# Expert stage of a two-layer encoder: two wide column chunks per expert instead of seven narrow ones

## Chip, cores and metric

One core of one Trainium2 chip. The metric is the device time of one execution in microseconds, from runs of the whole kernel; lower is better.

## Reference

The input is 256 tokens of width 1024, in fp32, and goes through two layers. Each layer has a latent attention (6 heads) with multi-scale pooling, then a channel mixer. The mixer of layer 0 is a dense SwiGLU of width 2816. The mixer of layer 1 is a top-2-of-8 expert SwiGLU of width 3584, and it is where the change is:

```python
def swiglu(h, w_gate, w_up, w_down):
    return (jax.nn.silu(h @ w_gate) * (h @ w_up)) @ w_down
...
    for e in range(N_EXPERTS):
        out = out + combine[..., e:e + 1] * swiglu(h, w_gate[e], w_up[e], w_down[e])
```

`w_gate` and `w_up` of an expert are 1024 x 3584, `w_down` is 3584 x 1024, all fp32: 44.04 MB an expert and 352.3 MB for the eight. Each weight is read once.

## The kernel before

**Visits.** After attention, dense mixer, attention and routing, eight visits follow, one an expert, in an order computed on the chip. A visit gathers the tokens of its expert into slots by a matmul with a selection matrix (`gather`, L1801): 64 main slots, and in five of the eight visits 32 extra slots beside them. Those five are called wide here; by turn order (0, 7, 1, 2, 6, 3, 4, 5) the visits go wide, narrow, wide, wide, narrow, wide, wide, narrow. At the end of a visit `scatter` (L1825) multiplies the expert's sums back to token positions and DVE adds them to `facc` (L1404).

**Matmuls.** The slots are the stationary operand and the weights stream past. With 64 slots a matmul takes half of the array's columns, so two of them (`j` = 0, 1) run side by side on different weight columns; with 32 slots four do. Everything is fp32, and the profile lists two records per matmul instruction, so 32 records of L1864 are 8 k-blocks x 2 `j` x 2.

**Before, a visit has seven chunks** of 512 columns. In each: gate and up of the extra slots (`gate_up_extra`, L1844), down of the extra slots for the chunk before (`down_extra`, L1879), gate and up of the main slots (`gate_up_main`, L1864), down of the main slots for the chunk before (`down_main`, L1895), then `turn_acts`: two transposes of the main activations (L1907) and one of the extra ones (L1911). ACT computes silu (L949, L956), DVE multiplies by up (L1381, L1389), ACT copies the transposed activations out of PSUM (L962, `aT_turned`). Gate and up of a chunk share a bank, 256 columns each for a `j`.

**Loads.** SP issues all weights in the order in which PE takes them, into a ring of 14 slots of 1 MiB (`RING_E`). A piece of gate and up is two k-blocks x 512 columns of both matrices in two DMAs (`load_pair`, L567): runs of 2 KB in HBM and in SBUF. A piece of down is two k-blocks of 128 rows, one row of 4 KB per partition and DMA (`load_down`, L576). A slot is loaded again once both `j` have used its piece (`wait_used`, L453).

**What sets the order.** Each engine's program is written out by hand. PE's order within a visit is `expert`; SP waits in order, so a piece that is not free holds every later one.

## Time and profile before

| | us |
|---|---|
| median of 3 runs | 1329.07 (1328.12 to 1330.23) |
| the profiled execution's own time | 1333.19 |
| its span, first to last instruction | 1331.4 |
| PE busy | 1253.5 (94%) |
| DVE busy | 327.4 (25%) |
| ACT busy | 274.4 (21%) |

The chain of work that ended last is 82% PE and 6% DMA by the profile. The mean granted clock of PE is 0.976 of full speed. The profile shows 224 DMAs of 512 KB each for gate, up and down of the experts.

### The profile page before, as it was taken

To read this page: it belongs to the slowest core of one execution; us is meant where nothing else is said; L and a number is where in the kernel's file an instruction comes from. 1 tells how busy PE (TensorE), PEld (TensorE's weight loads), DVE (VectorE), ACT (ScalarE), POOL (GpSimd) and SP (SyncE) were. 2 spreads that over 40 slices of the span, in tenths; PEclk is the share of its full clock that TensorE was granted. 3 is DMA by queue.
4 is the path that set the end of the run, shared out by engine and by line. 5 is a ranking of instruction groups with operands and counts; after the bars stand their busy time and mean duration, and the time that the engine had idled before them with its cause. 6 is when DMAs were issued, how large, how long until landed. Compare 5 with 4: busy or idle time off the path is not lost.

```text
span 1331.4 us, 21131 instructions
## 1 busy us (share of the span) xinstructions
PE 1253.5 (94%) x8477; PEld 675.0 (51%) x8477; DVE 327.4 (25%) x577; ACT 274.4 (21%) x496; POOL 40.2 (3%) x74
## 2 busy tenths in 40 slices
PE   5999999998997999998899999999989999999994
PEld 4887888886975344342344444434323444443321
DVE  3686555538664000110010011001001001100102
ACT  3475444436541000100000010000000001000101
POOL 2200000003100000000000000000000000000000
PEclk9999999999997999999899999999979999999997
DMA  8527555543384999999999999999999999999993
GB/s 296 178 64 253 202 184 186 184 169 101 136 312 167 350 348 380 394 394 394 394 394 394 393 393 387 352 392 394 394 393 394 393 393 394 382 352 388 393 394 153
DMA packets 189954, 419.74 MB, mean 315 GB/s; under 512 B 12256, under 2 KB 35056, under 8 KB 189856
## 3 DMA queue, kind: packets, MB, share of 16 engines
q1 hardware_dynamic: 187744, 412.07, 83.2%
q0 software_dynamic: 2112, 6.33, 1.5%
q8 instruction: 66, 1.08, 0.3%
q14 instruction: 32, 0.26, 0.1%
HBM read 417.30 MB, written 1.05 MB: 314 GB/s over the span
## 4 chain that ended last, share of the span: by engine, by line
PE 82%; DMA 6%; SPq 6%; ACT 3%; DVE 2%; issue 1%; DVEq 0%; ACTq 0%
PE bank L1864 25%; PE bank L1895 12%; PE bank L1844 9%; PE bank L1478 8%; PE bank L1482 7%; PE bank L1481 7%; PE bank L1879 5%; SPq L567 4%; DMA ring<-in_w_down_e 3%; PE bank L1801 2%; PE bank L1825 2%; DMA ring<-in_w_up_e 2%; SPq L576 1%; DMA raw<-in_w_in 1%; PE bank L1907 1%
## 5 line engine op out<-in xcount | busy, mean ns | idle before, releaser
L1864 PE MATMUL bank<-ring,xT 128*64 128x512 f32 x1792 | 401.4, 600 | 3.3 <-DMA ring<-in_w_up_e 3.2
L1864 PEld LDWEIGHTS bank<-ring,xT 128*64 128x64 f32 x1792 | 124.2, 138 | 255.0 <-issue 246.8
L1895 PE MATMUL bank<-ring,aT_turned 128*64 128x512 f32 x896 | 203.1, 593 | 6.2 <-DMA ring<-in_w_down_e 6.2
L1389 DVE TENSOR_TENSOR acts_main<-sg_main,bank 128x256 f32<-128x256 f32 x56 | 23.6, 422 | 501.6 <-ACT sg_main L956 501.6
L1844 PE MATMUL bank<-ring,xT 128*32 128x256 f32 x2240 | 133.9, 390 | 8.0 <-DMA ring<-in_w_up_e 8.0
L1895 PEld LDWEIGHTS bank<-ring,aT_turned 128*64 128x64 f32 x896 | 63.8, 137 | 136.2 <-issue 128.1
L956 ACT ACTIVATE sg_main<-bank 128x256 f32<-128x256 f32 x56 | 21.5, 384 | 466.4 <-PE bank L1864 466.4
L1844 PEld LDWEIGHTS bank<-ring,xT 128*32 128x32 f32 x2240 | 69.5, 111 | 65.0 <-issue 13.0
L1879 PE MATMUL bank<-ring,aT_turned 128*32 128x256 f32 x1120 | 69.1, 387 | 7.6 <-DMA ring<-in_w_down_e 5.9
L1478 PE MATMUL bank<-hi,eT_hi 128*128 128x512 f32 x176 | 70.4, 400 | 1.7 <-DVE eT_lo L1245 1.7
L1482 PE MATMUL bank<-hi,eT_lo 128*128 128x512 f32 x176 | 68.8, 391 | 0.0
L1481 PE MATMUL bank<-lo,eT_hi 128*128 128x512 f32 x176 | 68.7, 390 | 0.0
L962 ACT COPY aT_turned<-bank 128x384 f32<-128x384 f32 (+1 forms) x56 | 24.6, 439 | 170.7 <-PE bank L1911 104.1
L1381 DVE TENSOR_TENSOR acts_extra<-sg_extra,bank 128x128 f32<-128x128 f32 x35 | 10.1, 288 | 198.4 <-ACT sg_extra L949 198.4
L1215 DVE TENSOR_TENSOR lo<-raw,hi 128x2048 fp32r<-128x2048 f32 x22 | 50.2, 2291 | 24.7 <-ACT hi L862 24.7
L1208 DVE TENSOR_TENSOR piece_lo<-raw,piece_hi 128x1920 fp32r<-128x1920 f32 (+3 forms) x24 | 50.3, 2112 | 14.0 <-ACT piece_hi L741 13.9
L1879 PEld LDWEIGHTS bank<-ring,aT_turned 128*32 128x32 f32 x1120 | 36.2, 111 | 33.5 <-issue 4.9
L741 ACT CAST piece_hi<-raw 128x1920 fp32r<-128x1920 f32 (+3 forms) x24 | 41.5, 1754 | 14.6 <-DMA raw<-in_w_in 11.6
L862 ACT CAST hi<-raw 128x2048 fp32r<-128x2048 f32 x22 | 41.9, 1909 | 0.0
L949 ACT ACTIVATE sg_extra<-bank 128x128 f32<-128x128 f32 x35 | 9.7, 278 | 148.0 <-PE bank L1844 148.0
L1404 DVE TENSOR_TENSOR facc<-facc,bank 128x512 f32<-128x512 f32 x32 | 22.0, 688 | 72.1 <-PE bank L1825 72.1
L1478 PE MATMUL bank<-piece_hi,hT_hi 128*128 128x480 f32 x64 | 27.9, 435 | 10.1 <-DVE hT_lo L1082 7.4
(231 smaller groups left out, 1310.4 us busy)
## 6 DMA issues: line engine op xcount, KB each, us to landing
ring<-in_w_gate_e SPq DMA_DIRECT2D x224, 512.0 KB, 10.4
ring<-in_w_up_e SPq DMA_DIRECT2D x224, 512.0 KB, 11.5
ring<-in_w_down_e SPq DMA_DIRECT2D x224, 512.0 KB, 10.6
raw<-in_w_gate_d SPq DMA_DIRECT2D x11, 1024.0 KB, 5.2
raw<-in_w_up_d SPq DMA_DIRECT2D x11, 1024.0 KB, 7.8
raw<-in_w_down_d SPq DMA_DIRECT2D x11, 1024.0 KB, 8.0
raw<-in_w_out SPq DMA_DIRECT2D x8, 1024.0 KB, 4.8
raw<-in_w_in SPq DMA_DIRECT2D x8, 960.0 KB, 10.3
```

Of the source, the lines that this page charges most:

```text
L567: sp.dma_start(ring[s][:, :].rearrange("p (k w n) -> p k w n", k=2, w=2)[:, :, j, :], src[0, ts(e, 1), 2 * i * P:2 * (i + 1) * P, c * EC:( ...
L741: copy(piece_hi[i][:, words], slot(i % RING)[:, words]).then_inc(piece_rounded, 1)
L862: copy(half_gu(hi, s, i), half_gu(raw, s, i)).then_inc(gu_hi, 1)
L1208: V_.tensor_tensor(piece_lo[i][:, words], slot(i % RING)[:, words], f32v(piece_hi[i][:, words]), ALU.subtract)\
L1215: V_.tensor_tensor(lo[:, a:a + SLOT], raw[:, a:a + SLOT], f32v(hi[:, a:a + SLOT]), ALU.subtract)\
L1478: first = mm(dst, a_hi, b_hi, start=start, stop=False)
L1481: mm(dst, a_hi, b_lo, start=False, stop=False)
L1482: return mm(dst, a_lo, b_hi, start=False, stop=stop)
L1844: last = mm(A_EXTRA[j * EXTRA:(j + 1) * EXTRA, 0:2 * GWIDE].rearrange("p (a n) -> p a n", a=2), xt[:, k, MAIN:CAP], pair[:, :, j * GWIDE:( ...
L1864: last = mm(A_MAIN[j * MAIN:(j + 1) * MAIN, :].rearrange("p (a n) -> p a n", a=2), xt[:, k, 0:MAIN], pair[:, :, j * GROW:(j + 1) * GROW], ...
L1879: last = mm(D_EXTRA[j * EXTRA:(j + 1) * EXTRA, 0:256], aT_turned[:, GROW + k * EXTRA:GROW + (k + 1) * EXTRA], ring[s][:, a:a + 256], start ...
L1895: last = mm(D_MAIN[j * MAIN:(j + 1) * MAIN, :], aT_turned[:, (k % 2) * P + (k // 2) * MAIN:(k % 2) * P + (k // 2 + 1) * MAIN], ring[s][:, ...
```

## The change

Each visit now has two chunks, of 2048 and 1536 columns. Within a chunk all of gate comes first, then all of up. A gate or up piece is one k-block of 128 rows x the chunk's columns in one DMA (runs of 8 KB, or 6 KB in the second chunk). A down piece is still 1 MiB, in one DMA: each partition takes two adjacent rows of 4 KB (one run of 8 KB), out of the 8 (or 6) adjacent rows that belong to it in a half of the chunk. The ring has 18 slots instead of 14.

Because down's rows are now spread over the partitions with a stride of 8 or 6, the activation columns must be taken in the same order. The main slots get it from the transposes: these load their 128 stationary columns with a stride of 4 (3) elements from `acts_main`. The extra slots' gate and up matmuls (`project`) read the weights with a stride: runs of 4 elements of every 8 in the first chunk, 3 of every 6 in the second, written to consecutive columns of PSUM. Gate and up have banks of their own, 512 (384) columns wide; gather and scatter share the gate banks, and the transposes write into the up banks. In PE's order the first four k-blocks of gate come before the transposes of the chunk before, the last four after them, then down of the chunk before (in two halves), then up in three parts with gather, scatter and the transposes of the gates between them. Down waits for the transposed activations in SBUF as before. The loops for overflowing experts, which do not run with these inputs, are changed in the same way.

Core of the diff:

```diff
-EC = 512
-ECN = D_FFE // EC
+CHUNKS = (2048, 1536)
+ECN = len(CHUNKS)
...
+DOWN = tuple(f // (2 * P) for f in CHUNKS)
...
-RING_E = (0, 1, 6, 7, 12, 13, 15, 16, 14, 2, 8, 3, 9, 4)
+RING_E = (0, 1, 6, 7, 12, 13, 15, 16, 14, 2, 8, 3, 9, 4, 10, 5, 11, 17)
...
-    A_MAIN, A_EXTRA, D_MAIN, D_EXTRA, B_TURN, B_PG = bank[0], bank[1], bank[4], bank[5], bank[2], bank[3]
-    B_PAIR = (bank[6], bank[7])
+    G_MAIN, G_EXTRA, U_MAIN, U_EXTRA = (bank[0], bank[1]), bank[2], (bank[3], bank[4]), bank[5]
+    D_MAIN, D_EXTRA = bank[6], bank[7]
+    B_PAIR, B_PG = G_MAIN, G_EXTRA
...
-            def load_pair(x, e, c, i):
-                s, _, q = gu_piece(x, c, i)
-                ring_free(x, q)
-                for j, src in enumerate((w_gate_e, w_up_e)):
-                    sp.dma_start(ring[s][:, :].rearrange("p (k w n) -> p k w n", k=2, w=2)[:, :, j, :],
-                                 src[0, ts(e, 1), 2 * i * P:2 * (i + 1) * P, c * EC:(c + 1) * EC]
-                                 .rearrange("a (k p) n -> p (a k) n", p=P)).then_inc(weights_loaded[s], 16)
-
-                for k in range(2):
-                    first = c * EC + (2 * i + k) * P
-                    sp.dma_start(ring[s][:, k * D:(k + 1) * D],
-                                 w_down_e[0, ts(e, 1), first:first + P, :].rearrange("a p n -> p (a n)"))\
...
+            def load_rows(x, e, kind, c):
+                src = {"gate": w_gate_e, "up": w_up_e}[kind]
+                a, n = sum(CHUNKS[0:c]), CHUNKS[c]
+                for k in range(KD):
+                    q = piece_no(x, kind, c, k)
+                    ring_free(x, q)
+                    s = slot_of(x, q)
+                    sp.dma_start(ring[s][:, 0:n], src[0, ts(e, 1), k * P:(k + 1) * P, a:a + n].rearrange("a p n -> p (a n)"))\
+                        .then_inc(weights_loaded[s], 16)
+
+            def load_down(x, e, c):
+                for i in range(DOWN[c]):
+                    q = piece_no(x, "down", c, i)
+                    ring_free(x, q)
+                    s = slot_of(x, q)
+                    half, rows = CHUNKS[c] // 2, CHUNKS[c] // (2 * P)
+                    first, r = sum(CHUNKS[0:c]) + (2 * i // rows) * half, 2 * i % rows
+                    sp.dma_start(ring[s][:, :],
+                                 w_down_e[0, ts(e, 1), first:first + half, :]
+                                 .rearrange("a (p r) n -> p (a r n)", p=P)[:, r * D:(r + 2) * D])\
...
+            def silu(x, c):
+                w = CHUNKS[c] // 4
+                if wide(x):
+                    m = wide_before(x) * ECN + c
+                    act.wait_ge(extra_full, m * 8 + 4)
+                    activation(acts_extra[:, 0:w], G_EXTRA[:, 0:w], ACT.Silu).then_inc(extra_silu, 1)
+                wait_used(act, x, piece_no(x, "gate", c, KD - 1))
+                activation(acts_main[:, 0:w], G_MAIN[0][:, 0:w], ACT.Silu)
+                activation(acts_main[:, w:2 * w], G_MAIN[1][:, 0:w], ACT.Silu).then_inc(main_silu, 1)
...
+            def gate_up_product(x, c):
+                w = CHUNKS[c] // 4
+                if wide(x):
+                    m = wide_before(x) * ECN + c
+                    dve.wait_ge(extra_silu, m + 1)
+                    dve.wait_ge(extra_full, m * 8 + 8)
+                    V_.tensor_tensor(acts_extra[:, 0:w], acts_extra[:, 0:w], U_EXTRA[:, 0:w], ALU.mult).then_inc(extra_gated, 1)
+                dve.wait_ge(main_silu, chunks_before(x) + c + 1)
+                wait_used(dve, x, piece_no(x, "up", c, KD - 1))
+                V_.tensor_tensor(acts_main[:, 0:w], acts_main[:, 0:w], U_MAIN[0][:, 0:w], ALU.mult)
+                V_.tensor_tensor(acts_main[:, w:2 * w], acts_main[:, w:2 * w], U_MAIN[1][:, 0:w], ALU.mult).then_inc(main_gated, 1)
...
+            def project(x, kind, c, ks):
 
                 xt = xT[x % 2 if isinstance(x, int) else 0]
-                m = wide_before(x) * ECN + c
-                if c == 0:
-                    pe.wait_ge(xT_front, x + 1)
-                if not (isinstance(m, int) and m == 0):
-                    pe.wait_ge(extra_gated, m)
-                for k in range(KD):
-                    s, loaded, _ = gu_piece(x, c, k // 2)
-                    if k % 2 == 0:
-                        pe.wait_ge(weights_loaded[s], loaded)
-                    if c == 0 and k == 4:
-                        pe.wait_ge(xT_back, x + 1)
-                    pair = ring[s][:, (k % 2) * 2 * EC:(k % 2 + 1) * 2 * EC].rearrange("p (a n) -> p a n", a=2)
-                    for j in range(4):
-                        last = mm(A_EXTRA[j * EXTRA:(j + 1) * EXTRA, 0:2 * GWIDE].rearrange("p (a n) -> p a n", a=2),
-                                  xt[:, k, MAIN:CAP], pair[:, :, j * GWIDE:(j + 1) * GWIDE], start=(k == 0), stop=(k == KD - 1))
-                        if k == KD - 1:
-                            last.then_inc(extra_full, 1)
-
-            def gate_up_main(x, c):
-
-                xt = xT[x % 2 if isinstance(x, int) else 0]
-                n = chunks_before(x) + c
-                if c == 0:
-                    pe.wait_ge(xT_front, x + 1)
-                    pe.wait_ge(xT_back, x + 1)
-                if not (isinstance(n, int) and n == 0):
-                    pe.wait_ge(main_gated, n)
-                for k in range(KD):
-                    s, loaded, _ = gu_piece(x, c, k // 2)
-                    if k % 2 == 0:
-                        pe.wait_ge(weights_loaded[s], loaded)
-                    pair = ring[s][:, (k % 2) * 2 * EC:(k % 2 + 1) * 2 * EC].rearrange("p (a n) -> p a n", a=2)
-                    for j in range(2):
-                        last = mm(A_MAIN[j * MAIN:(j + 1) * MAIN, :].rearrange("p (a n) -> p a n", a=2),
-                                  xt[:, k, 0:MAIN], pair[:, :, j * GROW:(j + 1) * GROW], start=(k == 0), stop=(k == KD - 1))
-                        if k % 2:
-                            last.then_inc(weights_used[j], 1)
-
-            def down_extra(x, c):
+                main, extra = (G_MAIN, G_EXTRA) if kind == "gate" else (U_MAIN, U_EXTRA)
+                w, rows = CHUNKS[c] // 4, CHUNKS[c] // (2 * P)
+                if wide(x):
+                    for k in ks:
+                        piece = weights_of(x, piece_no(x, kind, c, k))
+                        for j in range(4):
+                            of_j = piece[:, (j // 2) * 2 * w:(j // 2 + 1) * 2 * w].rearrange("k (p r) -> k p r", r=rows)
+                            last = mm(extra[j * EXTRA:(j + 1) * EXTRA, 0:w].rearrange("s (p r) -> s p r", p=P),
+                                      xt[:, k, MAIN:CAP], of_j[:, :, (j % 2) * rows // 2:(j % 2 + 1) * rows // 2],
+                                      start=(k == 0), stop=(k == KD - 1))
+                            if k == KD - 1:
+                                last.then_inc(extra_full, 1)
+                for k in ks:
+                    piece = weights_of(x, piece_no(x, kind, c, k))
+                    for s in range(2):
+                        for j in range(2):
+                            last = mm(main[s][j * MAIN:(j + 1) * MAIN, 0:w], xt[:, k, 0:MAIN],
+                                      piece[:, (2 * j + s) * w:(2 * j + s + 1) * w], start=(k == 0), stop=(k == KD - 1))
+                            if s:
+                                last.then_inc(weights_used[j], 1)
...
+            def sum_down(x, c):
+
                 pe.wait_ge(aT_turned_ready, chunks_before(x) + c + 1)
                 if c == 0 and not (isinstance(x, int) and x == 0):
-                    pe.wait_ge(y_extra_ready, wide_before(x))
-                for k in range(4):
-                    s, loaded, _ = d_piece(x, c, k // 2)
-                    if k % 2 == 0:
-                        pe.wait_ge(weights_loaded[s], loaded)
...
+                each = CHUNKS[c] // 4 // P
+                main = acts_main[:, 0:2 * each * P].rearrange("s (p r) -> s r p", p=P)
+                extra = acts_extra[:, 0:each * P].rearrange("s (p r) -> s r p", p=P)
+                for s in range(2):
+                    for b in range(each):
+                        last = nc.tensor.transpose(U_MAIN[s][:, b * P:(b + 1) * P], main[:, s * each + b, :], ident[:, :])
                 if wide(x):
-                    m = wide_before(x) * ECN + c
-                    pe.wait_ge(extra_gated, m + 1)
-                    last = nc.tensor.transpose(B_TURN[:, GROW:GROW + P], acts_extra[:, :], ident[:, :])
+                    pe.wait_ge(extra_gated, wide_before(x) * ECN + c + 1)
+                    for b in range(each):
+                        last = nc.tensor.transpose(U_EXTRA[:, b * P:(b + 1) * P], extra[:, b, :], ident[:, :])
...
+                    n = chunks_before(x) + c
+                    before = (x, 0) if c else (x - 1, 1) if not alone and x else None
+                    if c == 0:
+                        pe.wait_ge(xT_front, x + 1)
+                        pe.wait_ge(xT_back, x + 1)
+                        if not (isinstance(x, int) and x == 0):
+                            pe.wait_ge(pgT_ready, x)
+                            pe.wait_ge(added, x * 4 if alone else (x - 1) * 4)
+                    else:
+                        pe.wait_ge(main_silu, n)
+                        if wide(x):
+                            pe.wait_ge(extra_silu, wide_before(x) * ECN + 1)
+                        if not alone and x < EXPERTS - 1:
+                            pe.wait_ge(xT_front, x + 2)
+                            pe.wait_ge(xT_back, x + 2)
+                        if not alone and x:
+                            pe.wait_ge(added, (x - 1) * 4 + 2)
+                    project(x, "gate", c, FIRST_K)
                     if before is not None:
-                        down_main(*before)
-                    turn_acts(x, c)
-                    if c in (1, 2) and not alone and x:
-                        scatter(x - 1, c - 1)
-                    if c == 3 and not alone and x < EXPERTS - 1:
-                        if x:
-                            pe.wait_ge(added, x * 4)
+                        turn_acts(*before)
+                    project(x, "gate", c, SECOND_K)
+                    if before is not None:
+                        sum_down(*before)
+                    elif not (isinstance(x, int) and x == 0):
+                        pe.wait_ge(aT_turned_ready, n)
+                    project(x, "up", c, FIRST_K)
+                    pe.wait_ge(main_silu, n + 1)
+                    if c == 0 and not alone and x < EXPERTS - 1:
                         gather(x + 1)
-                    if c == 4:
+                    if c and not alone and x:
+                        scatter(x - 1, 1)
+                    project(x, "up", c, SECOND_K[0:2])
+                    if c == 0 and not alone and x:
+                        if x < EXPERTS - 1:
+                            pe.wait_ge(xT_front, x + 2)
+                            pe.wait_ge(xT_back, x + 2)
+                        scatter(x - 1, 0)
+                    if c:
                         turn_gates(x)
+                    project(x, "up", c, SECOND_K[2:])
                 if alone or x == EXPERTS - 1:
-                    if wide(x):
-                        down_extra(x, ECN - 1)
-                    down_main(x, ECN - 1)
+                    turn_acts(x, 1)
+                    sum_down(x, 1)
```

## Rows read from the trace of the kernel before

**Rows 1.** The page: what the DMA engines moved, in 40 slices of the span.

```profile
GB/s 296 178 64 253 202 184 186 184 169 101 136 312 167 350 348 380 394 394 394 394 394 394 393 393 387 352 392 394 394 393 394 393 393 394 382 352 388 393 394 153
```

**Rows 2.** Windows: us, PE, PEld, DVE, ACT, POOL busy, PEclk, DMA share, GB/s.

```profile
422.96:1312.40 889.44, 863.23 (x6492) 344.97 (x6491) 76.69 (x197) 69.45 (x176) 0.00 (x0) 0.99 1.01 381
909.00:1005.00 96.00, 88.17 (x509) 31.93 (x507) 6.00 (x15) 7.11 (x18) 0.00 (x0) 0.93 1.04 394
1045.34:1166.27 120.93, 120.93 (x1074) 51.97 (x1073) 10.93 (x27) 9.90 (x25) 0.00 (x0) 1.00 1.04 390
1312.40:1331.40 19.00, 5.76 (x8) 1.84 (x8) 8.01 (x10) 5.42 (x10) 0.00 (x0) 0.60 0.15 58
```

**Rows 3.** The chain that ended last, expert stage: start us, us, what.

```profile
756.63 3.59 PE bank L1844 x64
760.22 1.73 PE bank L1879 x32
761.95 7.02 PE bank L1864 x32
768.96 3.43 PE bank L1895 x16
772.88 3.59 PE bank L1844 x64
...
880.04 7.02 PE bank L1864 x32
...
890.86 7.02 PE bank L1864 x32
...
1009.03 1.91 PE bank L1825 x4
...
1045.34 3.55 PE bank L1801 x32
...
1166.27 3.52 PE bank L1801 x32
```

**Rows 4.** Windows while gate and up pieces land (948), and while down pieces land.

```profile
948.00:952.00 4.00, 4.00 (x20) 1.21 (x16) 0.42 (x1) 0.39 (x1) 0.00 (x0) 1.00 1.05 386
958.00:960.00 2.00, 1.52 (x8) 0.29 (x4) 0.00 (x0) 0.35 (x1) 0.00 (x0) 1.00 1.04 414
972.00:976.00 4.00, 3.23 (x26) 0.89 (x20) 0.16 (x1) 0.28 (x1) 0.00 (x0) 0.50 1.03 409
```

**Rows 5.** Lines, shapes apart: count, busy us, mean ns, idle before.

```profile
L1844 PE MATMUL bank<-ring,xT 128*32 128x256 f32 x2240 | 133.9, 390 | 8.0 <-DMA ring<-in_w_up_e 8.0
...
L1481 PE MATMUL bank<-lo,eT_hi 128*128 128x512 f32 x176 | 68.7, 390 | 0.0
...
L1389 DVE TENSOR_TENSOR acts_main<-sg_main,bank 128x256 f32<-128x256 f32 x56 | 23.6, 422 | 501.6 <-ACT sg_main L956 501.6
L1404 DVE TENSOR_TENSOR facc<-facc,bank 128x512 f32<-128x512 f32 x32 | 22.0, 688 | 72.1 <-PE bank L1825 72.1
...
L962 ACT COPY aT_turned<-bank 128x384 f32<-128x384 f32 x35 | 16.8, 479 | 104.2 <-PE bank L1911 104.1
...
L1907 PEld LDWEIGHTS bank<-ident,acts_main 128*128 128x128 f32 x112 | 11.3, 140 | 46.5 <-issue 44.6 <-DVE acts_main L1389 1.9
...
L1481 PE MATMUL bank<-piece_lo,cT_hi 128*128 128x384 f32 x16 | 5.4, 335 | 0.0
```

**Rows 6.** Timeline of SP's DMA queue around the start of the expert stage.

```profile
400.26 1.18 SPq L567 DMA_DIRECT2D ring<-in_w_up_e  x1
428.60 2.52 SPq L576 DMA_DIRECT2D ring<-in_w_down_e  x4
```

**Rows 7.** Timeline of PE at the end of the expert stage.

```profile
1310.44 1.94 PE L1895 MATMUL bank<-ring,aT_turned 128*64 128x512 f32 x8 [0.45 <-DMA ring<-in_w_down_e]
1313.72 1.98 PE L1825 MATMUL bank<-y,pgT 64*128 64x512 f32 x4 [1.34 <-ACT y L970]
1316.48 3.78 PE L1825 MATMUL bank<-y,pgT 64*128 64x512 f32 x4 [0.78 <-DVE facc L1404]
```

More of the change, by code:

```diff
@@ L29 @@
 DCH = D_FF // FC
-EC = 512
-ECN = D_FFE // EC
+CHUNKS = (2048, 1536)
+ECN = len(CHUNKS)
+assert sum(CHUNKS) == D_FFE
 MAIN, EXTRA = 64, 32
@@ L906, in unit @@
                     if not (first and t == 0):
[L907 removed]
+                        silu_dense(u, t, rs["x", t])
                 def loaded_gu(c, s):
```

258 lines of the change are left out of this document (122 added, 136 removed).

## The prediction

> **What bounds the kernel now.** I read the 40 slices of the page first. From the fifteenth slice on, the DMA engines move 380 to 394 GB/s, with dips to 352 and 382 [rows 1]. That is the expert stage. In windows it lasts 889.4 us, from PE's first expert matmul at 422.96 to the end of its last down at 1312.4, and PE is busy for 863 us of it [rows 2]. So two resources are nearly full, and I had to ask which one ends last in each kind of visit.
>
> The chain answers it. In a wide visit PE runs without a gap: 3.59 + 1.73 + 7.02 + 3.43 us for the four groups of a chunk, 0.48 for the transposes, next chunk 16.25 us after the last (756.63 to 772.88) [rows 3]. A chunk's 6 MiB need 6.29 MB / 394 GB/s = 15.97 us, so PE is the slower by a hair. In a narrow visit a chunk takes PE only 10.82 us (880.04 to 890.86) [rows 3]; there DMA is the bound, PE waits, and its clock falls: 0.93 granted in the window 909 to 1005 with 394 GB/s throughout [rows 2].
>
> PE's own work in the stage, without waits: a wide visit is 120.93 us from gather to gather (1045.34 to 1166.27), fully busy at clock 1.00 [rows 2, 3]. A narrow one is 7 x 10.82 = 75.7, plus a gather 3.55 and two scatters of 1.91, 83.1 us [rows 3]. Five and three make 604.7 + 249.3; the first gather lies before 422.96 and the last scatter behind 1312.4, so 3.55 and 3.82 come off: **846.6 us**. The other 42.8 of the 889.4 are waits for weights and the half clock after them. They are what the change can win.
>
> **The loads.** While pieces of gate and up land (2 KB runs) the window shows 386 GB/s, while down lands (4 KB runs) 409 to 414 [rows 4]. For one of 16 engines that is 84.9 ns for 2 KB and, at 410, 159.8 ns for 4 KB: about 10 ns fixed and 74.9 for each 2 KB. Carried on (an estimate), 8 KB take 309.6 ns and 6 KB 234.7: 423 and 419 GB/s, 422 over a visit. An expert's 44.04 MB then take 104.4 us instead of 111.8. No row has an HBM run of 8 KB from these weights, so the bounds are 386 (the runs bring nothing) and 423; I take 422, as both rows lie on the rising line. The number of DMAs falls from 672 to 368, which SP does not feel.
>
> **Does DMA keep ahead of PE?** Five wide visits of some 122.6 us (below) against 104.4: there DMA waits for PE. In a narrow visit PE takes 83.1, DMA 104.4, a deficit of 21.3. The lead is the ring: 18 slots, of which PE holds up to 4 (a half of gate or up is read by the extra slots first, then released k-block by k-block), so 14 x 2.49 = 34.8 us. Before, the whole chunk's four pieces and two of down were held out of 14, and the ring was dry in each narrow visit. Every narrow visit now starts after a wide one with the ring full, ends with 13 us in hand, and a wide one refills it (+18.2). It starts full too: now SP issues the fourteenth piece at 400.26 and is blocked until 428.60 [rows 6], room enough for four more. So PE never waits for weights, and the stage becomes **PE's own work**.
>
> **What happens to PE's work.**
> - Columns streamed are the same. A main group of 512 columns is 3.43 / 4 = 0.858 us (both `j`); 32-slot groups of 256 columns take 1.73 / 4 = 0.433, twice that for 512 [rows 3]. A 384-column matmul is 55 ns shorter than one of 512 (335 against 390) [rows 5], by its columns alone. The transposes stay 147 in all.
> - Changes between 32, 64 and 128 array columns: 64 records of L1844 take 3.59 us where twice the 32 of L1879 make 3.46, and 32 of L1864 take 7.02 where twice L1895 makes 6.86 [rows 3]. A change of width costs at most 0.13 to 0.16 us. A wide visit goes from 21 to 34 of them (17 a chunk), a narrow one from 14 to 12. 13 x 5 x 0.13 = **+8.5 us**. The Trainium skill, page TensorEngine Tiling (Array Packing), section Key Properties, speaks against this order: "Changing tiling mode (not just tile) drains the TensorE". The trace agrees that a change costs something; by the rule alone the sum would grow too, without a size.
> - Strided weights of the extra slots, and strided stationary loads for the transposes: no row has either. The nearest are L1844, whose 256 columns come in two runs of 128, at no price beyond the width change [rows 3], and L1907's load of 140 ns [rows 5]. The lower bound is nothing, the upper one doubles both (all of a run fetched for half of it). I take nothing and keep the upper ends as rivals.
> - Waits that are new. PE waits for the product before the transposes: two multiplies, 0.69 us each at 512 columns by L1404 [rows 5], some 2 with the extra one, under four k-blocks of gate (8 x 0.858 = 6.9 us, 5.2 in the second chunk). It waits for the copies out of PSUM, up to three of about 0.6 (L962 takes 0.48 for 384) [rows 5], under the next four. Silu runs under down, 10 us or more. The copies behind gather and the adds behind scatter (2 x 0.69) have two k-blocks, 2.6 us at least. DVE and ACT queue nothing longer ahead of them, so all cost nothing; without that cover each would cost its 1.5 to 2 us, 16 times.
> - The last visit has no cover: product 2 x 0.555 (between 0.42 and 0.69), copies 2 x 0.48 [rows 5], some signals: **+2.6**.
> - The tail stays, except that the second scatter, 3.78 us at half clock against 1.98 for the first, follows dense work: **-1.8** of 19.0 [rows 2, 7].
>
> **Sum.** 846.6 + 8.5 + 2.6 = 857.7; 422.96 + 857.7 = 1280.7; with 17.2 of tail the span is 1297.9 against 1331.4, a gain of 33.5. The profiled execution's own time is 1333.19, 1.8 over its span; the median of the runs, 1329.07, is 4.1 under it. From the median: **1295.6 us**.
>
> **Rivals.**
> - **Long runs move no faster.** At 394 GB/s a narrow visit lacks 111.8 - 83.1 = 28.7 us of a lead of 14 x 2.66 = 37.3, and a wide one gives back 10.8. Visit by visit the lead goes 37, 9, 19, 30, 1, 12, 23, then 5 short. At 386 the two last narrow visits fall short by 6.5 and 13.8. 1301 to 1320 with some half clock. For it: no 8 KB row. Against: two rates that rise with the run.
> - **Only the 3-of-6 reads pay.** The second chunk's runs are 3 elements at steps of 6 and start at odd places, the first chunk's are 4 at steps of 8, all alike. Its share is 3/7 of 7 x 3.59 = 25.1 us a wide visit [rows 3], 53.8 in all. At a factor 1.5 that is +27: 1322; at 2, 1349; from 1.62 on the gain is gone. The Trainium skill, SBUF — State Buffer, section Door 1: The DMA port swizzle, says that SBUF has lines of 16 bytes and that an access crossing to a new line pays, full speed needing two hits a line. By that rule the first chunk is free and the second, with one single hit in each 48 bytes, may pay; no run here shows it.
> - **Every strided read of the 32-slot matmuls pays (slower).** Both chunks, 5 x 25.1 = 125.5 us of stream with PE as the bound; each per cent is 1.26 us. From 27% on the kernel is slower; at double, 1421. For it: four matmuls stream at once from such runs and no row has fewer than 128 columns in one. Against: two runs cost nothing.
> - **The stationary loads pay.** 147 transposes x 0.14 = 20.6 at double: up to 1316.
> - That the change doesn't do what it says would show as idle PE: a ring that drains because a wait is later than I read it. I put it into the spread of the first case.
>
> **Chances.** Forecast 0.70, slow loads 0.06, 3-of-6 0.12, all strides 0.08, stationary loads 0.04. A difference under 0.2% (2.7 us) can't be told from none here. Slower: 0.08 and a third of the 3-of-6 case, 0.12; within 0.2%: 0.02; faster: 0.86. The range starts at 1285, where the width changes cost nothing (-8.5) and the tail is a little shorter, and reaches to 1326, past slow loads, the stationary ones and a factor of about 1.5 on the 3-of-6 reads. Outside lie all strides, the upper part of the 3-of-6 case and some 0.06 of the first.
>
> **What would show it.** Right: in the expert stage PE busy near 100% at clock 1.00 in narrow visits too; narrow visits of 83 us, wide ones of 122 to 123; windows with 8 KB runs over 415 GB/s wherever SP isn't blocked, and SP blocked for much of a wide visit; hardly any idle time of PE behind a DMA of `ring`. Wrong: 32-slot groups of 512 columns above 0.87 us or of 384 above 0.65; steps between transposes over 0.2 us; PE waiting for `acts_main`, `aT_main` or `xT`; or windows of 394 GB/s with PE idle in narrow visits.

## The result, and the profile after

The changed kernel takes 1313.41 us (median of 4 runs, 1311.88 to 1313.79), the one before 1329.38 beside it (1328.12 to 1330.23): ratio 0.9878, interval 0.9861 to 0.9896. The gain is 16.0 us, where 33.5 was forecast. The profiled execution took 1311.88, with a span of 1310.1, 1.8 less.

The windows of the changed kernel (columns as in [rows 2]) show where PE stands: the whole expert stage, a stretch from one gather start to the next in a narrow and in a wide period, and the tail.

```profile
420.68:1293.17 872.49, 870.18 (x5787) 329.91 (x5787) 67.09 (x146) 55.35 (x113) 0.00 (x0) 1.00 0.96 384
563.27:657.34 94.07, 94.07 (x522) 35.55 (x520) 6.57 (x13) 6.49 (x13) 0.00 (x0) 1.00 1.01 420
657.34:783.02 125.68, 125.68 (x913) 47.16 (x912) 9.51 (x19) 7.86 (x16) 0.00 (x0) 1.00 1.01 404
1293.17:1310.10 16.93, 4.06 (x8) 1.34 (x8) 8.01 (x10) 5.42 (x10) 0.00 (x0) 0.67 0.16 64
```

The stage lasts 872.5 us, against 889.4 in [rows 2]. PE idles for 2.3 of them, where it idled for 26, and the granted clock is 1.00, narrow visits included; before, a narrow stretch had 0.93 [rows 2]. (A period from gather to gather is not one visit's work here: the gather for the next visit lies in the middle of a visit, so a part of the neighbour falls into each. A wide visit followed by another wide one fills a period, 125.7 us. From 783.02 to 991.75 the two periods around a narrow visit, 114.65 and 94.08, hold one wide and one narrow visit, so a narrow visit takes 83.05 us.) PE's waits from 420 to 1300, the first of the tail among them, hold none for a piece of `ring`. All of them (us in total, times, longest us):

```profile
PE bank L1846 <- ACT y L993: 1.3, 1, 1.3
PE bank L1918 <- DVE acts_main L1409: 1.2, 1, 1.2
PE bank L1903 <- ACT aT_main L985: 0.9, 1, 0.9
PE bank L1846 <- DVE facc L1424: 0.8, 1, 0.8
PE bank L1863 <- issue: 0.8, 1, 0.8
```

So the waits of the kernel before are gone and the bound is PE's own work. But that work is longer than forecast. The page's slices of what the DMA engines moved, beside [rows 1]:

```profile
GB/s 301 181 65 276 203 183 180 184 162 95 145 296 282 309 320 397 419 419 420 420 418 419 421 351 303 388 420 419 420 421 419 419 420 347 304 373 420 419 411 37
```

They lie at 418 to 421 GB/s where before they lay at 393 and 394, and dip to 303 and 304: SP is held by a full ring there, and DMA now waits for PE. Which group of PE is too long shows when its lines are listed with shapes apart (from 425 to 1293 us: count, busy us, mean ns, idle before):

```profile
L1872 PE MATMUL bank<-ring,xT 128*64 128x512 f32 x1022 | 227.5, 595 | 0.0
...
L1872 PE MATMUL bank<-ring,xT 128*64 128x384 f32 x1024 | 173.7, 489 | 0.0
L1863 PE MATMUL bank<-ring,xT 128*32 128x512 f32 x608 | 70.2, 596 | 0.0
L1863 PE MATMUL bank<-ring,xT 128*32 128x384 f32 x640 | 69.4, 570 | 0.0
```

With 64 slots a matmul of 384 columns is 106 ns shorter than one of 512 (489 against 595). With 32 slots it is only 26 ns shorter (570 against 596), and it is in these that the weights come 3 of 6. The timeline of one stretch in the second chunk of a wide visit says the same in groups of four k-blocks (start us, us, what):

```profile
673.87 3.42 PE L1863 MATMUL bank<-ring,xT 128*32 128x384 f32 x32
677.23 5.38 PE L1872 MATMUL bank<-ring,xT 128*64 128x384 f32 x32
682.54 1.16 PE L1918 MATMUL bank<-ident,acts_main 128*128 128x128 f32 x8
683.53 0.64 PE L1922 MATMUL bank<-ident,acts_extra 128*128 128x128 f32 x4
684.10 3.42 PE L1863 MATMUL bank<-ring,xT 128*32 128x384 f32 x32
```

By columns, 384 of them should take 3/4 of the 3.64 us that 32 records of 512 take in the first chunk, about 2.73. They take 3.42.

### The profile page after: what moved, and what is told of

The parts are those of the page before. It is cut to its first block and busy times, and to the rows that moved or that the text cites. A ratio compares the mean times of both kernels' runs of the same rounds, so it can differ in the third digit from the quotient of the medians.

```text
span 1310.1 us, 18586 instructions
## 1 busy us (share of the span) xinstructions
PE 1256.8 (96%) x7773; PEld 657.5 (50%) x7773; DVE 318.6 (24%) x528; ACT 260.4 (20%) x433; POOL 39.9 (3%) x74
## 5 line engine op out<-in xcount | busy, mean ns | idle before, releaser
L1872 PE MATMUL bank<-ring,xT 128*64 128x384 f32 (+1 forms) x2048 | 400.7, 542 | 0.0
L1872 PEld LDWEIGHTS bank<-ring,xT 128*64 128x64 f32 x2048 | 141.1, 137 | 254.0 <-issue 253.1
L1903 PE MATMUL bank<-ring,aT_main 128*64 128x512 f32 x896 | 197.7, 594 | 0.9 <-ACT aT_main L985 0.9
L1863 PE MATMUL bank<-ring,xT 128*32 128x512 f32 (+1 forms) x1280 | 143.3, 583 | 0.8 <-issue 0.8
L1903 PEld LDWEIGHTS bank<-ring,aT_main 128*64 128x64 f32 x896 | 62.5, 137 | 124.6 <-issue 123.5
L1863 PEld LDWEIGHTS bank<-ring,xT 128*32 128x32 f32 x1280 | 36.7, 110 | 88.7 <-issue 87.2
L1893 PE MATMUL bank<-ring,aT_extra 128*32 128x256 f32 x1120 | 64.6, 381 | 0.0
L1893 PEld LDWEIGHTS bank<-ring,aT_extra 128*32 128x32 f32 x1120 | 34.4, 110 | 35.7 <-issue 15.2
L1417 DVE COPY y<-bank 32x256 f32<-32x256 f32 x20 | 8.4, 422 | 135.2 <-PE bank L1893 135.0
L1497 PEld LDWEIGHTS bank<-hi,eT_hi 128*128 128x128 f32 x176 | 33.0, 188 | 8.1 <-DVE eT_lo L1268 1.9
```

Of the source, the lines that this page charges most:

```text
L1497: first = mm(dst, a_hi, b_hi, start=start, stop=False)
L1863: last = mm(extra[j * EXTRA:(j + 1) * EXTRA, 0:w].rearrange("s (p r) -> s p r", p=P), xt[:, k, MAIN:CAP], of_j[:, :, (j % 2) * rows // 2:( ...
L1872: last = mm(main[s][j * MAIN:(j + 1) * MAIN, 0:w], xt[:, k, 0:MAIN], piece[:, (2 * j + s) * w:(2 * j + s + 1) * w], start=(k == 0), stop=( ...
L1893: last = mm(D_EXTRA[j * EXTRA:(j + 1) * EXTRA, 0:256], aT_extra[:, a:a + EXTRA], piece[:, (k % 2) * D + j * 256:(k % 2) * D + (j + 1) * 25 ...
L1903: last = mm(D_MAIN[j * MAIN:(j + 1) * MAIN, :], aT_main[:, a:a + MAIN], piece[:, (k % 2) * D + j * BK:(k % 2) * D + (j + 1) * BK], start=( ...
```

## The experiments

Ratios are to the kernel before, run on the same chip beside them; its medians there were 1330.4, 1331.2 and 1330.4. "The change" is the changed kernel, 1313.41, from a batch of its own; run again in the last batch it took 1314.86, so a difference of less than 1.5 us between batches shows nothing. In each diff a removed line is one of the changed kernel.

**Plain reads in the second chunk.** The 32-slot matmuls of the second chunk read their columns in a row. Their activations then come in another order than down's rows, so the extra slots' share of the second chunk is another sum than the reference's; the amount of work is the same.

```diff
-                            last = mm(extra[j * EXTRA:(j + 1) * EXTRA, 0:w].rearrange("s (p r) -> s p r", p=P),
-                                      xt[:, k, MAIN:CAP], of_j[:, :, (j % 2) * rows // 2:(j % 2 + 1) * rows // 2],
-                                      start=(k == 0), stop=(k == KD - 1))
+                            of_j = of_j[:, :, (j % 2) * rows // 2:(j % 2 + 1) * rows // 2]
+                            to_j = extra[j * EXTRA:(j + 1) * EXTRA, 0:w].rearrange("s (p r) -> s p r", p=P)
+                            if c:
+                                of_j, to_j = piece[:, j * w:(j + 1) * w], extra[j * EXTRA:(j + 1) * EXTRA, 0:w]
+                            last = mm(to_j, xt[:, k, MAIN:CAP], of_j, start=(k == 0), stop=(k == KD - 1))
```

> The extra slots' matmuls of the second chunk read 384 consecutive columns instead of 3 of every 6; all instructions, loads and waits stay (the extra slots' activations of that chunk come in another column order, so their part of the output is not the reference's). Theory A, the 3-of-6 reads are what the forecast missed: the step of a group of four falls from 0.406 us to 0.323, 160 groups make 13.3 us, so about 1300 us. Theory B, the excess lies in the 34 width changes of a wide visit or in the transposes: the time stays within 2 us of 1313. Theory C, narrow matmuls of 384 columns cost more by themselves: the step stays at 0.40 and the time too.

Measured: 1300.66 us (1298.77 to 1302.24), ratio 0.9779 (0.9765 to 0.9793), 12.8 less than the change. Its lines with shapes apart and its timeline at the same place in the work:

```profile
L1867 PE MATMUL bank<-ring,xT 128*32 128x512 f32 x608 | 70.2, 596 | 0.0
...
L1867 PE MATMUL bank<-ring,xT 128*32 128x384 f32 x640 | 56.8, 490 | 0.0
```

```profile
679.89 2.79 PE L1867 MATMUL bank<-ring,xT 128*32 128x384 f32 x32
682.60 5.38 PE L1874 MATMUL bank<-ring,xT 128*64 128x384 f32 x32
```

Nothing else moved: the 512-column line is 70.2 us in both kernels, and the 384-column line falls from 69.4 to 56.8, by 12.6, which is the 0.63 us between 3.42 and 2.79 times 20 such stretches of 32 records. The 3-of-6 reads are the missing term.

**Adjacent rows within quarters.** Here a partition's adjacent down rows lie within a quarter of the chunk (4 or 3 rows), which is just the `j` of the 32-slot matmuls. They read their columns in a row in both chunks; the price is that two of the six down pieces of the second chunk come in two runs of 4 KB instead of one of 8, and that the transposes load with strides of 4 and 3. It computes the whole reference. (`down_blocks`, not shown, lists the blocks of 128 down rows in the order in which they are loaded. The split pieces are 16 of the 112, not the 8 of the expectation below.)

```diff
-                            of_j = piece[:, (j // 2) * 2 * w:(j // 2 + 1) * 2 * w].rearrange("k (p r) -> k p r", r=rows)
-                            last = mm(extra[j * EXTRA:(j + 1) * EXTRA, 0:w].rearrange("s (p r) -> s p r", p=P),
-                                      xt[:, k, MAIN:CAP], of_j[:, :, (j % 2) * rows // 2:(j % 2 + 1) * rows // 2],
+                            last = mm(extra[j * EXTRA:(j + 1) * EXTRA, 0:w], xt[:, k, MAIN:CAP], piece[:, j * w:(j + 1) * w],
...
-                    each = blocks // 2
+                    each = blocks // 4
...
-                        a = (k % each) * P + (k // each) * MAIN
+                        q, r = down_blocks(c)[k]
+                        a = ((q % 2) * each + r) * P + (q // 2) * MAIN
...
-                main = acts_main[:, 0:2 * each * P].rearrange("s (p r) -> s r p", p=P)
+                main = [acts_main[:, s * each * P:(s + 1) * each * P].rearrange("s (p r) -> s r p", p=P) for s in range(2)]
```

> Computes the whole reference. Each partition's adjacent down rows are taken within a quarter of a chunk (4 rows, or 3 in the second chunk) instead of a half, so that the extra slots read consecutive columns in both chunks; 8 of the 112 down pieces a layer third (two of six in the second chunk of each visit) have runs of 4 KB instead of 8. Theory A: as plain reads in the second chunk, 1299 to 1301 us, since 4-of-8 reads cost nothing and PE, not DMA, is the bound. If 4-of-8 reads cost something too, it is below that. If the loads matter, the 4 KB runs take back some of it (1303 or more). Theory B: 1313.

Measured: 1299.23 us (1298.94 to 1299.94), ratio 0.9768 (0.9755 to 0.9782), 14.2 less than the change; span 1297.3. This is a version that beats both kernels. The first chunk's reads, also plain now, give nothing (the 512-column line takes 70.2 us here too), nor do the smaller strides of the transposes, as the remaining 1.4 to the experiment before is inside the spread of its runs.

**Quarters, down in one pass.** Down of a chunk in one pass of all its k-blocks instead of two halves, which saves two width changes a chunk in wide visits.

```diff
-                for first in range(0, blocks, blocks // 2):
-                    ks = range(first, first + blocks // 2)
+                for first in (0,):
+                    ks = range(blocks)
```

> The quarters kernel, and down of a chunk in one pass instead of two halves: first all blocks of the extra slots, then all of the main ones. It saves two width changes in each of 10 wide downs, 20 x 0.10 to 0.13 = 2.0 to 2.6 us, and holds up to 8 down pieces instead of 4 in wide visits, where DMA is ahead. Theory A, the ring has room there: 1296.6 to 1297.5 us. Theory B, the lead that the narrow visits need is cut: PE waits for ring after wide visits and it takes 1300 or more.

Measured: 1299.09 us (1297.14 to 1301.05), ratio 0.9764 (0.9751 to 0.9777). In the traces a wide period goes from 123.10 to 122.57 us, over five wide visits some 2.7 us; the medians, with 3.9 us between the runs, can't show it, and 1299.09 lies between what the two theories named. Inconclusive for the time, clear for the size of a width change: about 0.13 us each (0.53 us for four).

**What each kind of read costs.** The 32-slot matmuls of each wide visit, chunk and matrix read their piece with another pattern, "run of step from start", with the same number of columns and the same writes. What the extra slots compute is another sum. One execution, for its trace alone.

```diff
+            READS = {(0, 0, "gate"): (4, 8, None), (0, 0, "up"): (512, 512, 0), (2, 0, "gate"): (4, 8, 2), (2, 0, "up"): (2, 8, 0),
+                     (3, 0, "gate"): (4, 8, 1), (3, 0, "up"): (4, 8, 3), (5, 0, "gate"): (2, 4, 0), (5, 0, "up"): (2, 8, 3),
...
+                first = min(j * w, CHUNKS[c] - span) // 4 * 4
+                return piece[:, first:first + span].rearrange("k (p r) -> k p r", r=step)[:, :, at_:at_ + run], run
...
```

> One look at prices, the changed kernel with the extra slots' gate and up matmuls reading their columns in another pattern in each wide visit (run of elements, step, start in the step); written to consecutive columns of PSUM as before, loads and waits unchanged, the extra slots' part of the output is not the reference's. 512 columns: 4 of 8 from 0/4, from 2, from 1, from 3; 2 of 4; 2 of 8 from 0 and from 3; 1 of 2; 1 of 4; 512 in a row. 384 columns: 3 of 6 from 0/3 and from 0; 3 of 8 from 0 and from 3; 3 of 4; 3 of 12; 2 of 4; 1 of 2; 1 of 4; 384 in a row. Theory A, what counts is how many aligned groups of four elements (16 bytes) are entered, a group read for fewer than two elements costing a stall: 4 of 8 from 0, 2 of 4, 3 of 8 from 0, 3 of 4, 3 of 12, 2 of 8 from 0, 1 of 2 run at the price of a row (0.43 us for a group of four matmuls at 512, 0.32 at 384), 4 of 8 from 1 and from 3, 3 of 6 and 3 of 8 from 3 cost more, 2 of 8 from 3 and 1 of 4 most, about double. Theory B, the run length counts: 4 of 8 is free from any start, all runs of 3 cost 0.41 at 384 columns, runs of 2 and 1 more still. Theory C, the step counts (24 bytes is no power of two): 3 of 8, 3 of 4 free, 3 of 6 and 3 of 12 not.

Measured: one execution, 1331.26 us. From its timeline, 32 records each; first 512 columns in a row (up of the first visit), then 4 of 8 from 2 (613), 2 of 8 from 0 (646), 4 of 8 from 1 (733), 4 of 8 from 3 (773), 2 of 4 (948), 2 of 8 from 3 (981) and 1 of 4 (1114):

```profile
442.18 3.64 PE L1881 MATMUL bank<-ring,xT 128*32 128x512 f32 x32
...
613.33 3.87 PE L1881 MATMUL bank<-ring,xT 128*32 128x512 f32 x32
...
646.20 3.87 PE L1881 MATMUL bank<-ring,xT 128*32 128x512 f32 x32
...
733.29 4.47 PE L1881 MATMUL bank<-ring,xT 128*32 128x512 f32 x32
...
773.54 4.48 PE L1881 MATMUL bank<-ring,xT 128*32 128x512 f32 x32
...
948.93 3.87 PE L1881 MATMUL bank<-ring,xT 128*32 128x512 f32 x32
...
981.79 7.48 PE L1881 MATMUL bank<-ring,xT 128*32 128x512 f32 x32
...
1114.44 7.40 PE L1881 MATMUL bank<-ring,xT 128*32 128x512 f32 x32
```

And of 384 columns: 3 of 6 (467), a row (507), 3 of 8 from 0 (673), 3 of 8 from 3 (712), 3 of 12 from 0 (841):

```profile
467.36 3.42 PE L1881 MATMUL bank<-ring,xT 128*32 128x384 f32 x32
...
507.48 2.79 PE L1881 MATMUL bank<-ring,xT 128*32 128x384 f32 x32
...
673.78 2.79 PE L1881 MATMUL bank<-ring,xT 128*32 128x384 f32 x32
...
712.63 3.82 PE L1881 MATMUL bank<-ring,xT 128*32 128x384 f32 x32
...
841.16 2.79 PE L1881 MATMUL bank<-ring,xT 128*32 128x384 f32 x32
```

The pattern is one of aligned groups of four elements. Three or four elements out of a group are free, whatever is skipped between groups (4 of 8 from 0, 3 of 4, 3 of 8 and 3 of 12 from 0 take exactly the time of a row). Two out of a group cost 4 to 6% (3.87 against 3.64 for 512 columns, 2.91 against 2.79 for 384), adjacent or not: 2 of 4, 1 of 2, 2 of 8 from 0, and 4 of 8 from 2, which takes two from each of two groups. A single one costs double: 1 of 4 takes 7.40, and 2 of 8 from 3, the same two adjacent elements as 2 of 8 from 0 (3.87) but on the two sides of a group's edge, takes 7.48. So it is neither the step nor the length of the run, but how many elements are taken of each aligned group. A run of 4 that begins at 1 or 3 leaves one element alone in a group, and costs 4.47. Within such a stretch four records, one of each `j`, start together, and the next four one step later: that step is 0.533 us against 0.429 for a row, a factor of 1.24, one element in four at double. A step of 6 brings every alignment in turn: 12 elements hold 3, 2 and 1 of the wanted six. One in six at double gives 1.17, with the pairs at 1.06 some 1.19; measured is 1.25 (0.404 against 0.3225). That remainder is open. In 3 of 8 from 3 one element in three is alone: 1.33 by the same reckoning, 1.37 with the pairs, and 3.82 against 2.79 is 1.37. Of the theories above it is A, except that pairs are not quite free.

**A ring of 14.** The change with the four new slots taken away.

```diff
-RING_E = (0, 1, 6, 7, 12, 13, 15, 16, 14, 2, 8, 3, 9, 4, 10, 5, 11, 17)
+RING_E = (0, 1, 6, 7, 12, 13, 15, 16, 14, 2, 8, 3, 9, 4)
```

> The changed kernel with its long runs and the ring cut to 14 slots. Short runs alone cost 8.5 us and short runs with 14 slots 30 us, so slots count more than my sum of leads gave. By that sum (10 pieces of 2.49 us = 24.9 against a deficit of 21.3) nothing is lost: 1313 to 1315 us. If the lead that can be used is smaller by the pieces in flight, as the short runs suggest (they should have fitted into 37 us and did not), 14 slots fall short by 5 to 9 us in each narrow visit: 1320 to 1335, with PE waiting for ring.

Measured: 1322.09 us (1319.61 to 1323.2), ratio 0.9932 (0.9917 to 0.9948), 8.7 more than the change. The forecast's own arithmetic, with 10 pieces of 2.49 us as the lead, 24.9 us against a deficit of 21.3, has no wait here. The timeline of PE has, at the start of up in the wide visit that follows the first narrow one:

```profile
650.58 1.92 PE L1863 MATMUL bank<-ring,xT 128*32 128x512 f32 x16
652.99 1.06 PE L1863 MATMUL bank<-ring,xT 128*32 128x512 f32 x8 [0.48 <-DMA ring<-in_w_up_e]
655.47 1.07 PE L1863 MATMUL bank<-ring,xT 128*32 128x512 f32 x8 [1.42 <-DMA ring<-in_w_up_e]
656.47 7.09 PE L1872 MATMUL bank<-ring,xT 128*64 128x512 f32 x32
```

All waits for the ring from 425 to 1300 (us in total, times, longest):

```profile
PE bank L1863 <- DMA ring<-in_w_up_e: 3.0, 3, 1.4
PE bank L1863 <- DMA ring<-in_w_gate_e: 1.3, 1, 1.3
```

The two narrow periods are 98.04 and 95.36 us instead of 94.07 and 94.08, 5.3 in all; wide periods are as long as before, 125.7. The other 3.4 of the 8.7 us are not seen as the ring's: in the profiled execution PE reaches the stage 2.1 us later than in that of the change (the gather ahead of it starts at 416.28 against 414.17, where the other variants have 413.1 to 414.5), and the last scatter takes 3.78 us against 2.08, which varies by execution (below). So 5.3 us is what the trace gives to the four slots.

**A ring of 14, the burst split.** The waits fall where a half's four pieces are first read by the extra slots alone: 32 records in 3.4 us ask for four pieces, 0.86 each, while DMA brings one in 2.5. If that burst is what makes the lead too short, reading them two by two, here in the first chunk of wide visits, cures it.

```diff
-                    project(x, "gate", c, FIRST_K)
+                    for first in (0, 2) if wide(x) and c == 0 else (0,):
+                        project(x, "gate", c, range(first, first + (2 if wide(x) and c == 0 else 4)))
...
-                    project(x, "up", c, FIRST_K)
+                    for first in (0, 2) if wide(x) and c == 0 else (0,):
+                        project(x, "up", c, range(first, first + (2 if wide(x) and c == 0 else 4)))
```

> The changed kernel with 14 slots, and in wide visits the first four k-blocks of gate and of up of the first chunk go in two projects of two k-blocks instead of one of four. In the kernel with 14 slots PE waited for loads in the extra slots' matmuls alone, in the first half of up of a wide visit that follows a narrow one. Theory A, that burst is what eats the lead: four pieces are asked for in 4 x 0.86 = 3.4 us and DMA brings one in 2.5, with pairs two are asked for and then 3.4 us of main matmuls follow. The waits (some 5 us in all, and the half clock they bring) mostly go, four more width changes a wide visit cost 5 x 4 x 0.11 = 2.2: 1316 to 1319 us. Theory B, the ring is simply short of pieces there: the waits move to later pieces, nothing is won and the changes cost 2 us: 1323 to 1325.

Measured: 1319.45 us (1317.0 to 1320.9), ratio 0.9923 (0.9901 to 0.9945), 2.6 less than a ring of 14 without the split (the runs of the two overlap slightly, and they are of two batches), and 4.6 more than the change in its own batch, just above what the first theory named. The trace is clearer: PE has no wait for `ring` left, and the narrow periods are 94.8 and 94.7. A wide period, from one of these gathers to the next, is longer:

```profile
659.07 3.81 PE L1820 MATMUL bank<-pick,h 128*128 128x96 f32 x32
...
785.32 3.79 PE L1820 MATMUL bank<-pick,h 128*128 128x64 f32 x32
```

126.25 us instead of 125.68, 0.57 for four more width changes, 0.14 each. The burst is the cause of the waits; what the split saves, the width changes take back, 2.9 us over five wide visits. Why the kernel stays another 1.7 us above the change is not shown; it is near the spread between batches.

**Short runs, ring of 18.** The same pieces, but gathered from runs of 2 KB (gate, up) and 4 KB (down), as before the change. The blocks read are of the right size but not the chunk's own columns and rows, so the sums are other ones.

```diff
-                    sp.dma_start(ring[s][:, 0:n], src[0, ts(e, 1), k * P:(k + 1) * P, a:a + n].rearrange("a p n -> p (a n)"))\
+                    b, step, at_ = (4, 896, 0) if c == 0 else (3, 1024, 512)
+                    sp.dma_start(ring[s][:, 0:n].rearrange("p (b n) -> p b n", b=b),
+                                 src[0, ts(e, 1), k * P:(k + 1) * P, 0:b * step].rearrange("a p (b n) -> p (a b) n", b=b)[:, :, at_:at_ + 512])\
...
-                    half, rows = CHUNKS[c] // 2, CHUNKS[c] // (2 * P)
-                    first, r = sum(CHUNKS[0:c]) + (2 * i // rows) * half, 2 * i % rows
-                    sp.dma_start(ring[s][:, :],
-                                 w_down_e[0, ts(e, 1), first:first + half, :]
-                                 .rearrange("a (p r) n -> p (a r n)", p=P)[:, r * D:(r + 2) * D])\
+                    first = sum(CHUNKS[0:c]) + 2 * i * P
+                    sp.dma_start(ring[s][:, :].rearrange("p (h n) -> p h n", h=2),
+                                 w_down_e[0, ts(e, 1), first:first + 2 * P, :].rearrange("a (h p) n -> p (a h) n", p=P))\
```

> The changed kernel with its loads in the runs of the kernel before: gate and up in runs of 2 KB, down in two runs of 4 KB, same pieces, same bytes, same number of DMAs, ring of 18 (the runs come from other columns and rows, so the experts' output is not the reference's). Theory A, PE is the bound and the long runs are spare: windows show 386 to 394 GB/s instead of 420, a narrow visit lacks 28.7 us of a lead of 37, so the time rises by 0 to 3 us (1313 to 1316). Theory B, the gain of the change came from the faster loads: it rises by half of the 16 us or more (1321 and above), with PE waiting for ring in narrow visits.

Measured: 1321.93 us (1321.26 to 1322.52), ratio 0.9936 (0.9921 to 0.9952), 8.5 more than the change. A window while gate and up land, one just behind the longest waits of PE, and these waits:

```profile
700.00:716.00 16.00, 16.00 (x128) 5.89 (x128) 0.00 (x0) 0.00 (x0) 0.00 (x0) 1.00 1.05 386
...
991.00:998.00 7.00, 7.00 (x28) 2.22 (x26) 0.00 (x0) 0.00 (x0) 0.00 (x0) 0.72 1.03 380
```

```profile
PE bank L1863 <- DMA ring<-in_w_up_e: 4.9, 3, 1.6
```

The rate is the 386 of [rows 4], so it is the runs that carry the changed kernel to 420. PE waits for `up` three times, 4.9 us, and the clock behind the last two is granted at 0.72 in the window from 991 to 998. The two narrow periods are 96.00 and 100.83 us, 8.7 more than in the change. I had expected the ring of 18 to cover nearly all of it (0 to 3 us); it does not.

**Short runs and a ring of 14.** Both taken back, the order of the change kept. The same blocks as in the kernel above.

```diff
-RING_E = (0, 1, 6, 7, 12, 13, 15, 16, 14, 2, 8, 3, 9, 4, 10, 5, 11, 17)
+RING_E = (0, 1, 6, 7, 12, 13, 15, 16, 14, 2, 8, 3, 9, 4)
```

> As the short runs, and the ring cut to 14 slots as before the change, so that of the change only the two chunks, their order and the one-by-one release of pieces are left. Theory A: a lead of 10 pieces of 2.66 us = 26.6 us against a deficit of 28.7 a narrow visit: some 2 us of waiting in each of three, with half clock after them +3 to +9 us (1316 to 1322). Theory B, ring and runs are the whole gain: back to 1327 to 1330 us plus what the 3-of-6 reads cost, 1330 or more.

Measured: 1343.83 us (1342.52 to 1345.85), ratio 1.0104 (1.0087 to 1.012), 30.4 more than the change. Its waits (us in total, times, longest):

```profile
PE bank L1863 <- DMA ring<-in_w_gate_e: 11.7, 8, 1.6
PE bank L1863 <- DMA ring<-in_w_up_e: 5.4, 4, 1.6
PE bank L1872 <- DMA ring<-in_w_up_e: 2.2, 5, 0.5
PE bank L1903 <- DMA ring<-in_w_down_e: 0.6, 1, 0.6
```

The two-chunk order without ring and runs is therefore 13.4 us slower than the kernel before (1343.83 against 1330.4). The 3-of-6 reads cost 12.6 us where PE is the bound; what they cost here was not tried. Taking away ring or runs alone costs some 8.6 us, both together 30.4: either of them covers most of the narrow visits' deficit, and the second adds only what the first leaves over.

**The change again**, in the last batch, as a measure of the spread between batches.

> The changed kernel itself once more, on this chip beside the others: 1312 to 1315 us, ratio 0.986 to 0.990 to the kernel before.

Measured: 1314.86 us (1314.39 to 1316.33), ratio 0.9889 (0.9872 to 0.9907). 1.5 us between batches is what a difference here must exceed. Its profiled execution (1315.14) has the same periods, 94.07 and 125.68, but its last scatter takes 3.19 us against 2.08, and its tail 18.2 against 16.9.

## Why the prediction was partly wrong

**Right: the bound moves to PE's own work.** PE busy for 870 of 872.5 us, clock 1.00, no wait for a piece of `ring`, SP held by a full ring. A narrow visit takes 83.05 us, 83.1 forecast. The clock and the waits of [rows 2] were what there was to win, and both experiments that bring DMA's waits back lose 8.5 and 8.7 us.

**Right: long runs move faster.** Forecast 422 GB/s from a line through the two rates of [rows 4]; measured 418 to 421.

**Wrong: the strided weight reads were taken at nothing.** This is the step that failed, a term with the wrong size: "I take nothing and keep the upper ends as rivals". For the first chunk nothing was right, 4 of 8 from 0 or 4 costs as much as a row (3.64 us both). For the second the 3-of-6 reads cost a factor of 1.25 in steps, 12.6 us in the trace and 12.8 to 14.2 in the medians. The mechanism stood among the rivals, with 53.8 us of stream; 25% of them is 13.5. The sign named for it, groups of 384 columns above 0.65 us, is in the trace: 0.81, two steps of 0.404. The nearest row that I used, L1844 with its two runs of 128 [rows 3], could not speak for runs of 3 elements. The Trainium skill, page SBUF — State Buffer, section Door 1: The DMA port swizzle, says that SBUF has lines of 16 bytes, that full bandwidth needs at least two hits a line and that crossing to a new line pays. By that rule the trace agrees in which reads pay (a group of four fp32 elements is 16 bytes, a single hit takes 7.40 us instead of 3.64), and differs in that two hits still cost 4 to 6%.

**Wrong: 4.1 us carried over.** The profiled execution of before, 1333.19, lay 4.1 over its median, and I subtracted as much from the new span. But in 24 more runs in three batches the kernel before ranged from 1328.15 to 1333.13, and the profiled execution was simply above all of them. The excess was that of one execution; where in it the excess lay is not shown, and nothing in the changed kernel answers to it (its profiled executions lie 1.5 under and 0.3 over their medians). Without this step the forecast is 1297.9 + 1.8 = 1299.7; with 12.6 for the reads 1312.3, against 1313.4 measured.

**Nearly right, and without effect: the lead.** 34.8 against 21.3 us left 13 in hand. The ring of 14 should by the same sum have been dry nowhere, and waited 4.3 us. What the sum missed is the burst: four pieces are asked for in 3.4 us while one arrives, which by an estimate takes some 6.6 us off any lead (4 x 2.49 less 3.4). It also took each piece at 1 MiB, where 16 of an expert's 46 are 768 KB: at 422 GB/s the mean piece is 2.27 us, so 14 of them are some 31.8 us and not 34.8, and ten 22.7 and not 24.9. With 18 slots both are still covered; with 14 the split of the burst alone removed the waits.

**Right: width changes.** 0.13 to 0.16 at most was read from [rows 3], 8.5 us in all. The traces with four fewer or four more of them in a wide period show 0.53 and 0.57 us, 0.13 to 0.14 each, 8.6 to 9.3 for the 65. A wide period without the 3-of-6 reads is 123.1 us, against 122.6 forecast. The Trainium skill, page TensorEngine Tiling (Array Packing), section Key Properties, says that a change of tiling mode drains TensorE; by that the trace agrees, with 0.13 to 0.14 us as its size here.

**Right: cover and the last visit; the tail by luck.** The end of the stage in the changed kernel, where nothing covers the product and the copies:

```profile
1277.81 1.46 PE L1872 MATMUL bank<-ring,xT 128*64 128x384 f32 x8
1280.51 1.07 PE L1918 MATMUL bank<-ident,acts_main 128*128 128x128 f32 x6 [1.25 <-DVE acts_main L1409]
1282.54 10.52 PE L1903 MATMUL bank<-ring,aT_main 128*64 128x512 f32 x48 [0.95 <-ACT aT_main L985]
1294.40 1.98 PE L1846 MATMUL bank<-y,pgT 64*128 64x512 f32 x4 [1.34 <-ACT y L993]
1297.16 2.08 PE L1846 MATMUL bank<-y,pgT 64*128 64x512 f32 x4 [0.78 <-DVE facc L1424]
```

1.25 and 0.95 are the 2.6 us forecast, less 0.4. The second scatter takes 2.08 instead of 3.78 [rows 7], and the tail 16.9 against 17.2 forecast. But dense work before it is not what decides: in another execution of the same kernel that scatter took 3.19 us and the tail 18.2, with a ring of 14 3.78 again. So the -1.8 was met in this execution and not as a rule. In the other 15 places no wait for `acts_main`, `aT_main` or `xT` shows.

**Right in effect: stationary loads.** Eight transposes take 1.16 us and four 0.64, under 0.16 each. The loads themselves did get longer, 211 ns in the mean for the main slots (207 for the extra ones) against 140 [rows 5], but they run beside the matmuls and the transposes come no later for it. The section on the change gives their strides wrongly: the main slots' are 8 and 6 elements, 4 and 3 are the extra ones'. Even so they cost PE nothing that shows. With strides of 4 and 3 for the main slots, in the quarters' order, a load takes 205 ns.

Taken together: stage 872.5 against 857.7 forecast, 14.8 more, 12.6 of it reads and 2.2 not itemized, some 0.5 in each wide visit; the stage began at 420.68 instead of the 422.96 that the forecast kept, which evens that out by luck; why it began earlier was not tried. In the experiment with plain reads in the second chunk the span is 1297.7, against 1297.9 forecast, an agreement that rests on the same luck.

## What to carry to other kernels

When rows are spread over partitions so that DMA runs get longer, count for each matmul that reads with a stride how many fp32 elements it takes out of each aligned group of four; three or four are free, two cost a few per cent and one costs double, and a run of three at a step of six brings some single ones wherever it starts. Choose the spread so that the stride lands on the cheap operand: here the transposes' stationary loads became longer, but beside other work, and the quarters' order is 14 us faster than the change with the same number of loads. A lead must be reckoned in bytes, and compared with the burst in which a consumer first asks for them, not only with the mean rates; and the excess of one profiled execution over its median is not a constant to subtract.

## What the runs showed of the hardware

- Moving fp32 operand of TensorE, 32 slots, four matmuls at once: a row of 512 columns 3.64 us for 32 records; two elements of each aligned group of four 3.87, one 7.40; two adjacent elements on the two sides of a group's edge 7.48.
- One core's weight stream reached 418 to 421 GB/s with runs of 6 and 8 KB, where runs of 2 KB gave 386 and those of 4 KB 409 to 414 [rows 4].
- Stationary loads of 128 columns with strides of 8, 6, 4 and 3 fp32 elements take 205 to 211 ns in the mean, against 140 without a stride [rows 5]; beside transposes of 0.15 us each this does not show.
- A change between 32 and 64 columns of the array costs 0.13 to 0.14 us, by the periods with four fewer or four more of them.
- Ring depth and transfer rate are not additive in this kernel: taken away alone they cost 8.7 and 8.5 us, together 30.4.
